# Indexer scores inside the input projection, and attention in eight half units

**Profiler page.** How to read it: one execution, slowest core, us unless ns; L and a number is a source line. 1 busy time by engine, 2 the same in 40 slices (tenths; PEclk the granted TensorE clock), 3 DMA queues, 4 the chain that set the end, 5 groups by cost and what they waited for, 6 DMA issues and landing times.

```text
span 3189.0 us, 40529 instructions
## 1 busy us (share of the span) xinstructions
PE 2982.5 (94%) x16544; PEld 2369.8 (74%) x16544; DVE 1621.7 (51%) x2512; ACT 1076.0 (34%) x1649; POOL 19.6 (1%) x57
## 2 busy tenths in 40 slices
PE   8789999878999979999999998899999999987998
PEld 7568876756887758888345997588877888665898
DVE  1644478164547853333697775633336333313654
ACT  1433277243336742121305232422214222212433
POOL 0000000000000000000000000000000000000000
PEclk9999999999999989999999999999999999998999
DMA  6457688455678932232212002322222222120452
GB/s 256 195 200 290 258 338 341 169 212 206 256 275 321 355 141 92 93 105 79 106 67 93 1 1 106 119 94 104 92 79 93 92 98 100 53 79 14 158 182 96
DMA packets 69102, 479.25 MB, mean 150 GB/s; under 512 B 7377, under 2 KB 10833, under 8 KB 11729
## 3 DMA queue, kind: packets, MB, share of 16 engines
q1 hardware_dynamic: 67616, 473.16, 40.0%
q10 hardware_dynamic: 1328, 3.90, 0.3%
HBM read 475.98 MB, written 1.05 MB: 150 GB/s over the span
## 4 chain that ended last, share of the span: by engine, by line
PE 77%; DVE 6%; PEld 6%; ACT 5%; issue 2%; DMA 2%; PEldq 2%; DVEq 0%; ACTq 0%; SPq 0%
PE ps L610 19%; PE ps L611 19%; PE ps L612 19%; PE ps L602 7%; PEld ps L602 5%; PE ps L2191 2%; PE ps L1892 1%; PE ps L1601 1%; PE ps L2234 1%; PE ps L916 1%; PE ps L1616 1%; PE ps L1979 1%; ACT w_hi L623 1%; PE ps L2233 1%; DMA ring<-in_moe_up 1%
## 5 line engine op out<-in xcount | busy, mean ns | idle before, releaser
L631 DVE TENSOR_TENSOR w_lo<-ring,w_hi 128x1024 fp32r<-128x1024 f32 x560 | 680.0, 1223 | 699.0 <-ACT w_hi L623 693.5
L623 ACT ACTIVATE w_hi<-ring 128x1024 fp32r<-128x1024 f32 x560 | 590.8, 1059 | 902.2 <-PE ps L612 751.8
L610 PE MATMUL ps<-x_hi,w_hi 128*128 128x512 f32 (+1 forms) x1472 | 539.1, 366 | 23.5 <-DVE x_lo L1038 12.0
L612 PE MATMUL ps<-x_hi,w_lo 128*128 128x512 f32 (+1 forms) x1472 | 537.9, 365 | 0.0
L611 PE MATMUL ps<-x_lo,w_hi 128*128 128x512 f32 (+1 forms) x1472 | 537.8, 365 | 0.0
L610 PEld LDWEIGHTS ps<-x_hi,w_hi 128*128 128x128 f32 x1472 | 279.9, 190 | 71.5 <-issue 24.2
L612 PEld LDWEIGHTS ps<-x_hi,w_lo 128*128 128x128 f32 x1472 | 279.5, 190 | 44.1
L611 PEld LDWEIGHTS ps<-x_lo,w_hi 128*128 128x128 f32 x1472 | 279.8, 190 | 43.6
L602 PE MATMUL ps<-HM,ring 128*128 128x256 f32 (+1 forms) x864 | 266.8, 471 | 9.6 <-ACT HM L1027 6.3
L610 PE MATMUL ps<-h_hi,w_hi 128*128 128x512 f32 (+1 forms) x704 | 255.2, 362 | 0.0
L611 PE MATMUL ps<-h_lo,w_hi 128*128 128x512 f32 (+1 forms) x704 | 255.2, 362 | 0.0
(11 more groups left out here) (409 smaller groups left out, 4244.9 us busy)
## 6 DMA issues: line engine op xcount, KB each, us to landing
ring<-in_moe_up SPq DMA_DIRECT2D x128, 1024.0 KB, 5.3
ring<-in_ff_up SPq DMA_DIRECT2D x88, 1024.0 KB, 4.8
ring<-in_ada SPq DMA_DIRECT2D x72, 1024.0 KB, 5.4
ring<-in_moe_down SPq DMA_DIRECT2D x64, 1024.0 KB, 5.4
ring<-in_ff_down SPq DMA_DIRECT2D x44, 1024.0 KB, 4.7
ring<-in_w_in SPq DMA_DIRECT2D x14, 1024.0 KB, 7.4
ring<-in_even_in SPq DMA_DIRECT2D x10, 1024.0 KB, 4.8
ring<-in_w_o SPq DMA_DIRECT2D x8, 1024.0 KB, 7.3
```

Source lines behind the costliest of these rows:

```text
L610: pe.matmul(dst, hi, xh, start=start, stop=False, skip_group_check=True)
L612: return pe.matmul(dst, lo, xh, start=False, stop=stop, skip_group_check=True)
L623: act.activation(w_hi[:, j % HALVES, :], ring[:, u % SLOTS, (j % 2) * D:(j % 2 + 1) * D], ACT.Copy)\
L631: dve.tensor_tensor(w_lo[:, j % HALVES, :], ring[:, u % SLOTS, (j % 2) * D:(j % 2 + 1) * D], w_hi[:, j % HALVES, :].bitcast(F32), ALU.subt ...
```

**Old kernel.**

| what | value |
|---|---|
| median of three runs | 3193.77 us |
| profiled execution, first to last instruction | 3189.0 us |
| TensorE busy with matmuls | 2982.5 us, 94% of the span |
| VectorE busy | 1621.7 us, 51% |
| ScalarE busy | 1076.0 us, 34% |
| mean granted TensorE clock | 0.978 of full |
| chain that ended last | 77% TensorE, 6% VectorE, 6% weight loads, 5% ScalarE |
| 92 to 148 us (attention of layer 0): TensorE busy, granted clock | 41.39 of 56.00 us, 0.94 |

**Computes.**

```python
def hybrid_mixer(h, w_in, ...):                      # block 1, both layers
    proj = h @ w_in
    qa, kva, kr, dq, dk, dv, iq, ik, iw = jnp.split(proj, SPLIT_POINTS, axis=-1)
    out_a = mla_group(qa, kva, kr, ...)              # 8 heads, causal softmax over 256 keys
    out_b = dsa_group(dq, dk, dv, iq, ik, iw, slopes, n_keep)
    return jnp.concatenate([out_a, out_b], axis=-1) @ w_o
...
def dsa_group(...):                                  # per block of 128 queries; n_keep = 64
        rel = jax.nn.relu(jnp.einsum('bthd,bsd->bths', iqb, ik) * (IDX_DIM ** -0.5))
        score = jnp.einsum('bths,bth->bts', rel, iwb)
        score = jnp.where(key_idx <= tq, score, -jnp.inf)
        _, sel = lax.top_k(score, n_keep)
        ...                                          # softmax over the selected keys, minus slope * distance
...
def gqa_attend(q, k, v):                             # block 2, odd layer: 8 heads, 2 key heads, 512 keys
    s = jnp.einsum('bqhgd,blhd->bhgql', q, k) * (ATT_HEAD_DIM ** -0.5)
    p = jax.nn.softmax(s, axis=-1).astype(v.dtype)
    return jnp.einsum('bhgql,blhd->bqhgd', p, v)
```

**Change tried.** In the input projection of block 1 the columns are put in another order (the indexer's first), the banks of the projection go from eight to four, and the two tiles' indexer scores, their head sums, the search for the best keys and the selection run there. Both attentions, of block 1 and of the odd layer, go from four units of 2048 columns to eight of 1024, with four score buffers, two pairs of score banks, and the scores of three units issued before the first transposes. The modulation groups of block 1 move: products are issued apart from their turns, the first group in attention after the third unit's scores, the last ahead of the last mix.

```diff
+UNITS = 8
+PE_UNITS = ["Q0", "Q1", "Q2"] + [x for u in range(UNITS) for x in [f"T{u}"] + [f"Q{u + 3}"] * (u + 3 < UNITS) + [f"B{u}", f"M{u}"]]
...
-        S1, PT1 = [s.take(2048), s.take(2048)], [s.take(16, P), s.take(16, P)]
+        S1, PT1 = [s.take(1024) for _ in range(4)], [s.take(8, P), s.take(8, P)]
...
+        def attend_pe(pe, name, scores, mix, S, PT, RB):
...
+            def scored(u):
+                if u >= 2:
+                    pe.wait_ge(dve_done, st.v("dve", f"A{u - 2}"))
+                scores(pe, u).then_inc(pe_done, st.one("pe", f"Q{u}"))
+
+            scored(0)
+            if rope_:
+                modulation_turn(pe, site_banks[rope_], sites[rope_][0] // MOD_GROUP)
+                modulation_kept(pe, rope_)
+            scored(1)
+            scored(2)
+            if first:
+                modulation_product(pe, site_banks[first], sites[first][0] // MOD_GROUP)
+            for u in range(UNITS):
+                pe.wait_ge(act_done, st.v("act", f"E{u}"))
+                for b in range(8):
+                    ins = pe.transpose(flat[:, 2048 + b * P:2048 + (b + 1) * P], S[u % 4][:, b * P:(b + 1) * P], ident)
+                ins.then_inc(pe_done, st.one("pe", f"T{u}"))
+                if first and u == 0:
+                    modulation_turn(pe, site_banks[first], sites[first][0] // MOD_GROUP)
+                if u + 3 < UNITS:
+                    scored(u + 3)
+                pe.wait_ge(dve_done, st.v("dve", f"N{u}"))
+                if u:
+                    pe.wait_ge(act_done, st.v("act", f"B{u - 1}"))
+                elif first:
+                    modulation_kept(pe, first)
+                for i in range(2):
+                    ins = pe.matmul(ps[:, 7, i * P:(i + 1) * P], RB[:, u % 2, i, :], ident, start=True, stop=True)
+                ins.then_inc(pe_done, st.one("pe", f"B{u}"))
+                if last and u == UNITS - 1:
+                    modulation_product(pe, site_banks[last], sites[last][0] // MOD_GROUP)
+                pe.wait_ge(act_done, st.v("act", f"P{u}"))
+                if u:
+                    pe.wait_ge(dve_done, st.v("dve", f"O{u - 1}"))
+                mix(pe, u, PT[u % 2]).then_inc(pe_done, st.one("pe", f"M{u}"))
+            if last:
+                modulation_turn(pe, site_banks[last], sites[last][0] // MOD_GROUP)
             pe.drain().then_inc(pe_done, 1)
...
+            for u in range(UNITS):                       # ScalarE, after powers(0), powers(1)
+                act.wait_ge(pe_done, st.v("pe", f"T{u}"))
+                copy(fl(PT[u % 2]), flat[:, 2048:3072]).then_inc(act_done, st.one("act", f"P{u}"))
...
+                act.wait_ge(pe_done, st.v("pe", f"B{u}"))
+                copy(fl(RB[:, u % 2, :, :]), ps[:, 7, 0:2 * P]).then_inc(act_done, st.one("act", f"B{u}"))
+                if u + 2 < UNITS:
+                    powers(u + 2)
...
+            for u in range(UNITS):                       # VectorE, after A0 A1 N0 A2 N1
+                if u + 3 < UNITS:
+                    scaled(u + 3)
...
+                if u + 2 < UNITS:
+                    divided(u + 2)
...
+            def columns_(c):                             # the input projection on TensorE
+                wt = unit_here(pe, st.u0 + c // 2 + (c >= 4))
+                if c >= 3:
+                    pe.wait_ge(act_done, st.v("act", ("c0", "c1", "c2", "rows")[c - 3] if c < 7 else f"c{c - 4}"))
...
+            pe.wait_ge(act_done, st.v("act", "c2"))
+            index_scores(pe, 0).then_inc(pe_done, st.one("pe", "I0"))
+            for c in range(3, 8):
+                columns_(c)
+            pe.wait_ge(act_done, st.v("act", "R0"))
+            index_scores(pe, 1).then_inc(pe_done, st.one("pe", "I1"))
+            for c in range(8, 14):
+                columns_(c)
             pe.drain().then_inc(pe_done, 1)
...
+        def in1_dve(dve, link, n):
+            st = enter(dve, n)
+            for t in range(TT):
+                dve.wait_ge(act_done, st.v("act", f"R{t}"))
+                last = head_sum(dve, link, t)
...
+                best_keys(dve, link, t, KEEP // 8)
+                select_keys(dve, link, t)
...
         def rms1_pe(pe, n):
             st = enter(pe, n)
-            index_scores(pe, 0).then_inc(pe_done, st.one("pe", "I0"))
...
-            modulation(pe, n, site_banks[n])
             pe.drain().then_inc(pe_done, 1)
+            pe.wait_ge(mod_cond, sites[n][2])
+            modulation_product(pe, site_banks[n], sites[n][0] // MOD_GROUP)
...
         def rope1_pe(pe, n):
             st = enter(pe, n)
-            index_scores(pe, 1).then_inc(pe_done, st.one("pe", "I1"))
...
-            modulation(pe, n, site_banks[n])
+            modulation_product(pe, site_banks[n], sites[n][0] // MOD_GROUP)
```

More of the change, by code:

```diff
@@ L78 @@
 MOD_GROUP = 4
[L80 to L88, removed]
+UNITS = 8
+PE_UNITS = ["Q0", "Q1", "Q2"] + [x for u in range(UNITS) for x in [f"T{u}"] + [f"Q{u + 3}"] * (u + 3 < UNITS) + [f"B{u}", f"M{u}"]]
+ACT_UNITS = ["E0", "E1"] + [x for u in range(UNITS) for x in [f"P{u}", f"B{u}"] + [f"E{u + 2}"] * (u + 2 < UNITS)]
+DVE_UNITS = ["A0", "A1", "N0", "A2", "N1"] + [x for u in range(UNITS)
+                                              for x in [f"A{u + 3}"] * (u + 3 < UNITS) + [f"O{u}"] + [f"N{u + 2}"] * (u + 2 < UNITS)]
+HEAD_AT = [4 * (h % 4 // 2) + 2 * (h % 2) + h // 4 for h in range(H)]
 SLOPES = [2.0 ** (-8.0 * (h + 1) / H) for h in range(H)]
@@ L282, in build @@
         IW, QN, QR = s.take(TT, H), s.take(4, T), s.take(2, T)
-        S1, PT1 = [s.take(2048), s.take(2048)], [s.take(16, P), s.take(16, P)]
+        S1, PT1 = [s.take(1024) for _ in range(4)], [s.take(8, P), s.take(8, P)]
         SC, SB, top8 = s.take(TT, 2, T), s.take(TT, H, T), s.take(8)
-        RB1, mx1, inv1 = s.take(2, 4, P), s.take(H), s.take(H)
+        RB1, mx1, inv1 = s.take(2, 2, P), s.take(4), s.take(4, 4)
         RT = HM[:, :, T:N2]
@@ L323, in build @@
         AQ, AK, SQq, SQk = s.take(AH, T), s.take(AKV, N2), s.take(AH, T), s.take(AKV, N2)
-        AV, S2, PT2 = s.take(4, AKV * AD), [s.take(2048), s.take(2048)], [s.take(16, P), s.take(16, P)]
-        RB2, mx2, inv2 = s.take(2, 4, P), s.take(4), s.take(4)
+        AV, S2, PT2 = s.take(4, AKV * AD), [s.take(1024) for _ in range(4)], [s.take(8, P), s.take(8, P)]
+        RB2, mx2, inv2 = s.take(2, 2, P), s.take(2), s.take(4, 2)
         OT2 = HM[:, :, 0:T]
@@ L496, in build @@
             n = f"b1.{l}."
[L497 to L500, removed]
+            order = lambda index: ["c0", "c1", "c2", "rows", f"{index}0", "c3", "c4", "c5", "c6", "c7", f"{index}1"] + [f"c{c}" for c in range(8, 14)]
+            st = stage(n + "in", pe=order("I"), act=order("R"), dve=["h0"])
+            st.u0 = unit_count[0]
+            for c in (0, 1, None, 2, 3, 4, 5, 6):
+                tensor, at, width, last = (w["w_in_rows"], 0, DC * 72, "rows") if c is None else (w["w_in"], c, UNIT, f"c{2 * c + 1}")
+                streams.append((lambda picked, tensor=tensor[l], at=at: tensor[at], width, pe_done, st.v("pe", last)))
+                unit_count[0] += 1
+            stage(n + "rms", pe=["sums"], act=["sq", "inverse"])
             modulation_site(n + "rms", 4, (2, 3), n + "rms")
@@ L504, in build @@
             stream(st, w["w_ukv"][l], 1, 11, 1)
-            stage(n + "rope", pe=["I1", "swapped"], act=["R1"])
+            stage(n + "rope", pe=["swapped"])
             modulation_site(n + "rope", 4, (2, 3))
-            stage(n + "attend", pe=PE_ORDER1, act=ACT_ORDER1, dve=[x for x in DVE_ORDER1 if x[0] not in "habc"])
-            for u, m in MOD_IN_ATTEND.items():
-                modulation_site(n + u, m, (6, 7))
+            stage(n + "attend", pe=PE_UNITS, act=ACT_UNITS, dve=DVE_UNITS)
+            modulation_site(n + "attend_first", 4, (6, 7))
+            modulation_site(n + "attend_last", 4, (2, 3))
             out_stage(n + "out", w["w_o"][l])
@@ L866, in out_pe @@
             for d in range(DC):
+                if d == 2 and name[:-3] + "attend_last" in sites:
+                    modulation_kept(pe, name[:-3] + "attend_last")
                 wt = unit_here(pe, st.u0 + d // 2)
@@ L1068, in idle @@
             eng.drain().then_inc(done, 1)
-        def attend_pe(pe, name, order, scores, mix, block_of, S, PT, RB):
+        def attend_pe(pe, name, scores, mix, S, PT, RB):
             st = enter(pe, name)
@@ L1079, in attend_pe @@
             n = name[:-len("attend")]
[L1080 to L1104, removed]
@@ new lines, in attend_pe @@
+            rope_, first, last = [n + x if n + x in sites else None for x in ("rope", "attend_first", "attend_last")]
+            def scored(u):
[7 more added lines that the diff above has]
+            scored(1)
@@ L1116, in attend_act @@
+        def attend_act(act, name, heads, S, PT, RB):
             st = enter(act, name)
             flat = ps[:].rearrange("p a b -> p (a b)")
[L1118 to L1130, removed]
-                else:
```

(179 more changed lines are left out.)

45 lines of the change are left out of this document (23 added, 22 removed).

**Estimate beforehand.** Block 1 was taken to run almost wholly on TensorE, which waits around its attention. Savings of 5 (layer 0), 10 (layer 1) and 11 us (odd attention) sum to 26 of 3193.8 us, giving 3168 us, range 3156 to 3182.

**Effect.** The changed kernel takes 3154.27 us, median of four runs (3152.75 to 3155.98); the kernel before took 3193.04 us over the four runs timed with it.

The account below looks back on a forecast made before the run.

Parts of the forecast that it names:

- The first transposes right behind the late modulation product: Block 1's attention: three half units of scores go ahead of that product, so transposes follow it directly; about 8 us saved per layer.
- Half of four 2 us waits: Block 1's attention units: half-size copies with the next unit's scores beneath them halve TensorE's waits for ScalarE; 4 us more per layer.
- The index products: Block 1's input projection: two products of 1.15 us each, formerly under or ending a ScalarE wait, lengthen it; roughly 1.5 us net per layer.
- A 5 us stall in layer 0: Layer 0's projection: with four banks it needs ScalarE's first copies at about 23 us, but they begin at 27.68; minus 5 us.
- The odd attention 63 to 52 us: Odd layer's attention: TensorE's matmuls need about 42 of 63 us at full clock; with scores ahead 52 expected, 11 saved.
- The rival, a serial chain paid eight times: Attentions: transpose, copy, mix stay serial, paid eight times not four, about 8 us more each; with the stall 3215 us; slower: 0.05.

**Why the prediction was wrong.**

The direction was right; the gain, forecast as 26 us, was 39 between the medians and 35 between the profiled executions. The main cause: TensorE hardly waits in the three attentions any more, because scores of later units are issued ahead, into a second pair of banks and beneath ScalarE's copies, and because VectorE is free for them. In the odd layer's attention, which went from 63.5 us to 45.9, its waits for VectorE's maxima, ScalarE's copies and VectorE's divisions fell from 15.5 us to 2.4, and its granted clock rose from 0.88 to 0.94. Taking one part of this away from the changed kernel (3154.3 us) cost 26 us (one pair of banks: 3180.6 us), 11 us (scores behind the mix, with VectorE's order to match: 3165.2), 27 us (the same without that: 3181.1) or 20 us (the indexer's work kept in the attention: 3174.4). The first, second and last of these add up to 57 us, more than the gain, so the parts need each other and none has a share of its own. All these runs kept the half units, and in three of the four more than half of the gain was gone: half size isn't enough for it. What half size would give by itself is not shown.

The forecast was 5 us from layer 0 of block 1, 10 from layer 1 and 11 from the odd attention; the traces show 9.8, 12.0 and 17.6. By step:

- **The first transposes right behind the late modulation product, about 8 us a layer: right.** Measured 7.8 us in layer 1 (25.3 to 17.5 us between the rotary products and the first transposes) and 7.7 in layer 0. But this needs the indexer's move, which the forecast had booked only as a cost: with the indexer kept in its place the stretch took 25.9 us in layer 1.
- **Half of four 2 us waits, 4 us a layer: mis-sized.** Measured 6.8 us in layer 1 (41.3 to 34.5). The waits are not halved but covered: with eight units only the last few mixes wait (0.85 us and 0.67 us), the rest not at all. With the scores issued behind the mix, and VectorE's order to match, six of the eight mixes in a layer of block 1 and all eight in the odd one wait 0.67 us or more.
- **The index products, about 1.5 us net a layer: too small.** The preparation got 2.6 us longer in layer 1 and 4.9 in layer 0. In layer 1 the two products cost 2.15 us in the projection, and only the second gave its 1.08 us back where it had stood. In the place of the first TensorE now waits 2.39 us for ScalarE's squares, about as long as a shorter wait, the product and another wait had taken together (2.1 us). The modulation's transposes and a wait for its copy now stand between the products of the up projection (0.60 and 0.35 us), behind a wait for the next weights (1.51 us).
- **A 5 us stall in layer 0, because ScalarE's first copies begin at 27.68 us: this step failed.** I took TensorE to need them at about 23 us. The index product that waits for them stands behind three column groups and the row product, at 25.91 us; and the constants that ScalarE waits for landed at 22.09 us, not 24.86, so that its copies were done at 25.86. In the five other kernels with the new order of weights the constants landed at 22.02 to 22.22 us, and TensorE waited 0.27 to 0.91 us for the copies: the stall was 0.91 us at most. Layer 0 gained 9.8 us, not 5, but not mainly by this: its preparation still got 4.9 us longer, of which 1.6 us are the products for the means, which ran at a granted clock of 0.58 (1.00 in layer 1). That is 1.6 us less than the forecast's 6.5; another 3.0 come from the units, 7.0 us shorter where 4 were forecast.
- **The odd attention 63 to 52 us: this step failed by most.** It took 45.9 us. I had taken TensorE's matmuls to need about 42 us at the full clock and left 10 us above that for filling, waits and the lower clock; both were too much. After the change a full unit takes 4.83 us at a granted clock of 1.00, from its transposes at 2869.74 us to the next at 2874.57, so that eight need about 39 us (an estimate from this row), and all the rest took 7. The ramp to the first transposes fell from 17.2 to 8.5 us: two units' scores in separate banks run back to back, where a single pair adds two waits of 2.88 and 2.77 us and the lower clock after each (16.8 us measured with one pair). The rest fell from 46.4 to 37.4 us, at a granted clock of 1.00 from the first transposes on, 2.4 GHz, where the kernel before had 0.96.
- **The rival, a serial chain paid eight times, about 3215 us: did not come about.** Its own terms, three times 8 us and the 5 us stall, come to 3223 us and not 3215. It names a real cost, though. When the scores stood behind the mix with VectorE's order unchanged, most of the later units waited 1.74 to 1.88 us and 27 us were lost.

The Trainium skill, Perfetto Trace Analysis, section Optimizing Tensor Performance, says that independent matmul groups should rotate through different PSUM banks, so that the evacuation of one overlaps the next one's matmuls. The runs agree: the second pair of banks was worth 26 us here.

The Trainium skill, Perfetto Trace Analysis, section Optimization Strategy, reads the same gap repeating on the busiest engine as a sign that buffers may be too few. The runs agree in part: the 2 us gap in each of block 1's units before went away with smaller units in more buffers, but it came back as 0.67 us with the same buffers when only the order of issue changed.

What stays open: half units with neither a second pair of banks nor scores ahead were not tried, nor 2048-column units with two sets of banks, which would take all eight of the kernel's banks. Nor did any run put back the modulation's turns alone. They are part of what block 1 gained: in layer 1, between the rotary products and the output projection, TensorE waited 3.4 us for ScalarE's copies of the modulation before and 0.3 after, where the whole stretch got 14.6 us shorter.

**What to carry to other kernels.**

Size the units of a softmax attention so that two sets of scores fit into the accumulator banks; then issue the later unit's scores between the transposes and the mix, and order the elementwise engine so that nothing the matmul engine needs next stands behind an instruction that waits for it. Judge such changes together: the indexer's move alone lost about 8 us and the half units without it gained nothing in block 1, yet both together gained 22 us there. Where an engine works in order, a single late operand (here a modulation unit behind the third scores) hands its delay on to all that follows, so look at what stands behind each wait.

**What the runs showed that I had not expected.**

A short wait costs twice. With one pair of score banks two waits of 2.8 us in the odd attention, with scores of 3.75 us at half the clock between them, kept the granted clock of the ramp at 0.50, that is at 1.2 GHz throughout, and the first eight transposes took 1.91 us, not 1.04:

```profile
2868.90:2885.60 16.70, 11.04 (x12) 3.69 (x13) 5.59 (x8) 3.04 (x8) 0.00 (x0) 0.50 0.00 0
```

In the changed kernel the scores that follow the same 8.87 us idle gap run without a wait, and the clock is up again by the third unit (granted 1.00, 1.98 us). Three of its units in a row took 8.4 us, where the three units with waits took 16.8.
